# Two groups of 32 array columns for the two matmuls of a sample's retention output

### Which function is being tuned?

```
S_t = gamma * S_{t-1} + k_t v_t^T        # state, 256 x 512 for each head and sample
o_t = q_t S_t                            # 1 x 512
o_t = o_t * rsqrt(mean(o_t^2) + eps)     # norm of the head
out = silu(g_t) * o_t
```

### Which lines change?

`sample_o` gives its second matmul the array columns 32 to 63 (`tile_position=(0, 32)`) and PSUM partitions 32 to 47 of bank 3, where both had used columns 0 to 31 and partitions 0 to 15. Each half is now an accumulation of 16 matmuls of its own. At the end of a head the two partial sums are added: ScalarE copies the second from PSUM to a new SBUF buffer `sos` (`o_copy_s`), VectorE adds the first to it there (`sample_sum`), and the square and the gate read `sos` where they had read bank 3. `sos` lies where `SG[2]` of the next stage lies, so ScalarE waits for the last gate before it writes `SG[2]`. VectorE's `sample_gate` moves behind `go` of its chunk, and ScalarE's `o_square_s` behind `v_evac`. The numbers and shapes of TensorE's instructions and their order stay as they were.

```diff
@@ pe_program
             if b == 0:
-                if due(gos_ok, h):
-                    eng.wait_ge(gos_ok, h)
+                if due(so_sum, h):
+                    eng.wait_ge(so_sum, h)
             for hf in range(2):
-                ins = eng.matmul(PS[0:NS, 3, :], qsel[:, hf, b, :], SDb[n % 2][:, hf, :],
-                                 start=(b == 0 and hf == 0), stop=(b == NCH - 1 and hf == 1))
+                ins = eng.matmul(PS[32 * hf:32 * hf + NS, 3, :], qsel[:, hf, b, :], SDb[n % 2][:, hf, :],
+                                 start=(b == 0), stop=(b == NCH - 1), tile_position=(0, 32 * hf))
             ins.then_inc(so_full, 1)
@@ act_program
+        def o_copy_s(h):
+            if due(so_full, 16 * (h + 1)):
+                eng.wait_ge(so_full, 16 * (h + 1))
+            if due(gos_ok, h):
+                eng.wait_ge(gos_ok, h)
+            eng.copy(out=sos[0:NS, :], in_=PS[32:32 + NS, 3, :]).then_inc(so_hi, 1)
@@ o_square_s
-            eng.activation(out=sq[0:NS, :], in_=PS[0:NS, 3, :], func=AF.Square, scale=DV ** -0.5, accum_out=stat[0:NS, 8:9]).then_inc(os_sq, 1)
+            eng.activation(out=sq[0:NS, :], in_=sos[0:NS, :], func=AF.Square, scale=DV ** -0.5, accum_out=stat[0:NS, 8:9]).then_inc(os_sq, 1)
@@ the loop of act_program
             if c == 1 and h > 0:
-                o_square_s(h - 1)
+                o_copy_s(h - 1)
             if n + 1 < N:
                 v_evac(n + 1)
+            if c == 1 and h > 0:
+                o_square_s(h - 1)
@@ behind the loop
         a_sig(1)
+        o_copy_s(3)
         o_square_s(3)
+        if due(gos_ok, 4):
+            eng.wait_ge(gos_ok, 4)
         a_sig(2)
@@ dve_program
+        def sample_sum(h):
+            if due(so_hi, h + 1):
+                eng.wait_ge(so_hi, h + 1)
+            TT(out=sos[0:NS, :], in0=PS[0:NS, 3, :], in1=sos[0:NS, :], op=ALU.add).then_inc(so_sum, 1)
@@ sample_gate
-            STT(out=gos[0:NS, :], in0=PS[0:NS, 3, :], scalar=stat[0:NS, 8:9], in1=sgs[0:NS, :], op0=ALU.mult, op1=ALU.mult).then_inc(gos_ok, 1)
+            STT(out=gos[0:NS, :], in0=sos[0:NS, :], scalar=stat[0:NS, 8:9], in1=sgs[0:NS, :], op0=ALU.mult, op1=ALU.mult).then_inc(gos_ok, 1)
@@ the loop of dve_program
             if n > 0:
                 sample_state(n - 1)
+            if c == 1 and h > 0:
+                sample_sum(h - 1)
...
-            if c == 1 and h > 0:
-                sample_gate(h - 1)
...
             STT(out=go[n % 2], in0=PS[:, 6, :], scalar=stat[:, 4 + n % 4:5 + n % 4], in1=sg[n % 3], op0=ALU.mult, op1=ALU.mult).then_inc(go_ok, 1)
+            if c == 1 and h > 0:
+                sample_gate(h - 1)
             if qk_slot(n) is not None:
                 rotary(m + 1, qk_slot(n))
```

More of the change, by code:

```diff
@@ L186, in build_program @@
     ksv = view(TMf, 25088, [256], BF16); qsel = view(TMf, 25600, [2, 16, 16], BF16)
+    sos = view(TMf, 26624, [DV], F32)
     XB = [view(GTf, 33024 + 4096 * i, [D], F32) for i in range(3)]
@@ L228, in build_program @@
     ksv_ok = sem("ksv_ok"); ksel_ok = sem("ksel_ok"); qsel_ok = sem("qsel_ok"); skv_full = sem("skv_full"); sst = sem("sst")
-    sd_bf = sem("sd_bf"); so_full = sem("so_full"); os_sq = sem("os_sq"); os_ve = sem("os_ve"); os_rs = sem("os_rs")
+    sd_bf = sem("sd_bf"); so_full = sem("so_full"); so_hi = sem("so_hi"); so_sum = sem("so_sum"); os_sq = sem("os_sq"); os_ve = sem("os_ve"); os_rs = sem("os_rs")
     gos_ok = sem("gos_ok"); gos_t = sem("gos_t"); gos_ev = sem("gos_ev")
@@ L742, in g_evac, with o_square_s @@
             eng.activation(out=sg[n % 3], in_=PS[:, 2, :], func=AF.Silu).then_inc(g_ev, 1)
-        def o_square_s(h):
+        def o_copy_s(h):
             if due(so_full, 16 * (h + 1)):
                 eng.wait_ge(so_full, 16 * (h + 1))
+            if due(gos_ok, h):
+                eng.wait_ge(gos_ok, h)
+            eng.copy(out=sos[0:NS, :], in_=PS[32:32 + NS, 3, :]).then_inc(so_hi, 1)
+        def o_square_s(h):
+            if due(so_sum, h + 1):
+                eng.wait_ge(so_sum, h + 1)
             if due(os_sq, h):
@@ L1108, in dve_program @@
         a_mul(1)
+        sample_sum(3)
         sample_gate(3)
```

### What does the profiler show before the change?

How to read it: one execution, slowest core, us unless ns; L and a number is a source line. 1 busy time by engine, 2 the same in 40 slices (tenths; PEclk the granted TensorE clock), 3 DMA queues, 4 the chain that set the end, 5 groups by cost and what they waited for, 6 DMA issues and landing times.

```text
span 1561.1 us, 23353 instructions; the slowest of 8 cores (1553.8 to 1561.1 us)
## 1 busy us (share of the span) xinstructions
PE 1476.4 (95%) x7960; PEld 728.5 (47%) x7960; DVE 705.9 (45%) x850; ACT 516.9 (33%) x913; POOL 239.6 (15%) x442
## 2 busy tenths in 40 slices
PE   2789999999999999999999989999999999999997
PEld 1334434344444434555555445545554555455543
DVE  1556666666665763111246654455224221322246
ACT  2357455445455454111244521145110111011122
POOL 2223122222222221000123310022000000000011
PEclk9999999999999999999999999999999999999999
DMA  9489679868867778341220083053143330330013
GB/s 187 112 191 234 160 174 197 208 176 168 205 185 186 184 189 195 47 62 21 39 34 12 1 133 58 1 140 97 35 59 49 55 55 6 49 55 1 1 61 157
DMA packets 136852, 163.05 MB, mean 104 GB/s; under 512 B 39264, under 2 KB 94944, under 8 KB 136736
## 3 DMA queue, kind: packets, MB, share of 16 engines
q1 hardware_dynamic: 84816, 114.71, 25.8%
q0 software_dynamic: 51488, 46.66, 22.1%
q10 hardware_dynamic: 432, 0.18, 0.1%
HBM read 155.63 MB, written 44.17 MB: 128 GB/s over the span
## 4 chain that ended last, share of the span: by engine, by line
PE 90%; DMA 2%; issue 2%; DVE 2%; ACT 2%; POOL 1%; SPq 0%; ACTq 0%; POOLq 0%; DVEq 0%
PE PS L316 14%; PE PS L700 10%; PE PS L685 10%; PE PS L689 10%; PE PS L309 7%; PE PS L377 7%; PE PS L641 4%; PE PS L365 4%; PE PS L604 3%; PE PS L598 3%; PE PS L545 3%; PE PS L559 3%; DMA GT<-xp 2%; PE PS L478 2%; PE PS L399 2%
## 5 line engine op out<-in xcount | busy, mean ns | idle before, releaser
L316 PE MATMUL PS<-W,XT 128*128 128x512 bf16 (+1 forms) x1088 | 258.5, 381 | 0.8 <-ACT TM L742 0.7
L1244 DVE TENSOR_TENSOR MT<-PS,TM 128x384 bf16<-128x384 f32 (+2 forms) x110 | 64.6, 587 | 238.7 <-PE PS L689 235.1
L685 PE MATMUL PS<-XT,W 128*128 128x384 bf16 (+2 forms) x880 | 171.5, 338 | 0.3 <-ACT XT L936 0.3
L689 PE MATMUL PS<-XT,W 128*128 128x384 bf16 (+2 forms) x880 | 171.5, 338 | 0.0
L948 ACT ACTIVATE TM<-PS 128x384 f32<-128x384 f32 (+2 forms) x110 | 56.7, 516 | 346.1 <-PE PS L685 284.7
L700 PE MATMUL PS<-W,MT 128*128 128x512 bf16 (+1 forms) x748 | 162.3, 379 | 0.0
L316 PEld LDWEIGHTS PS<-W,XT 128*128 128x128 bf16 (+1 forms) x1088 | 101.8, 98 | 111.0 <-issue 9.3
L309 PE MATMUL PS<-XT,W 128*128 128x384 bf16 (+2 forms) x640 | 124.3, 350 | 3.5 <-ACT XT L728 3.5
L1319 POOL TENSOR_TENSOR stat<-stat,cstt 128x1 f32<-128x1 f32 (+1 forms) x119 | 25.3, 213 | 623.9 <-ACT TM L820 311.2
L377 PE MATMUL PS<-GT,W 128*128 128x384 bf16 (+2 forms) x640 | 118.2, 338 | 0.0
L689 PEld LDWEIGHTS PS<-XT,W 128*128 128x128 bf16 x880 | 86.1, 98 | 67.4
(11 more groups left out here) (117 smaller groups left out, 1866.6 us busy)
## 6 DMA issues: line engine op xcount, KB each, us to landing
MT<-st_in SPq DMA_DIRECT2D x64, 512.0 KB, 5.4
rss<-MT SPq DMA_DIRECT2D x64, 512.0 KB, 4.0
W<-w_in POOLq DMA_DIRECT2D x16, 1024.0 KB, 13.9
W<-w_ffn_in POOLq DMA_DIRECT2D x10, 1024.0 KB, 13.7
GT<-xp SPq DMA_DIRECT2D x16, 512.0 KB, 9.4
TM<-xp SPq DMA_DIRECT2D x16, 512.0 KB, 3.5
yp<-TM SPq DMA_DIRECT2D x16, 512.0 KB, 2.7
TM<-cs SPq DMA_DIRECT2D x12, 384.0 KB, 5.0
```

What stands on the lines that cost most here:

```text
L316: ins = eng.matmul(PS[0:e - a, bank, :], XT[:, kc, a:e], w[:, kc, :], start=(kc == 0), stop=(kc == 7))
L685: ins = eng.matmul(PS[:, pr[0], 0:e - a], w[:, kc, (fl % 4) * 128:(fl % 4 + 1) * 128], XT[:, kc, a:e], start=(kc == 0), stop=(kc == 7))
L689: ins = eng.matmul(PS[:, pr[1], 0:e - a], w[:, kc, (fl % 4) * 128:(fl % 4 + 1) * 128], XT[:, kc, a:e], start=(kc == 0), stop=(kc == 7))
L1244: TT(out=MT[:, un[2], a:e], in0=PS[:, pr[1], 0:e - a], in1=SL[gi % 3][:, 0:e - a], op=ALU.mult).then_inc(f_done, 1)
```

### How long did it take before?

| | |
|---|---|
| median of 3 runs | 1563.55 us (1562.97 to 1563.77) |
| the profiled execution | 1562.69 us |
| its span on the slowest core (core 5) | 1561.1 us |
| spans of the eight cores | 1553.8 to 1561.1 us |
| TensorE busy | 1476.4 us, 95% |
| VectorE, ScalarE, GpSimd busy | 45%, 33%, 15% |
| chain that ended last | TensorE 90% |

### What did the forecast say?

The prediction took TensorE as the bound, busy 1476.4 of 1561.1 us. Pairs -11.0, ends of heads +3.9 and behind the loop +0.6 gave -6.5, so 1563.55 becomes 1557.0 us; range 1552.0 to 1561.5, about 0.86.

### Faster or slower?

About level: a run takes 0.49% less time than it did.

| | before | after |
|---|---|---|
| median of 4 runs | 1563.66 us (1562.97 to 1564.70) | 1556.12 us (1555.62 to 1556.39) |
| ratio, 95% interval | | 0.9951 (0.9934 to 0.9968) |
| span of the profiled execution, slowest core | 1561.1 us | 1554.8 us |
| chunks 16 to 62, median of the cores | 385.85 us | 380.30 us |
| scores of chunk 63 to the first matmul of merge unit 8 | 36.44 us | 36.59 us |

The account below looks back on a forecast made before the run.

Parts of the forecast that it names:

- The overlap: In `sample_o`, the second matmul, in its own column group, no longer starts 0.22 us after the first.
- rival 1: The `sample_o` pairs do not overlap; no gain, only the new waits: +4.0, 1567.6 us; chance 0.08.
- Its size: Second `sample_o` matmul starts 0.03 us after the first, gaining 0.19 a pair; 58 pairs give 11.0.
- rival 2: In `sample_o`, the second weight load waits for the first matmul: +9.8, 1573 us; chance 0.03.
- The room ahead of `v_proj`: Between L742's end and `v_proj`, 0.37 less a 0.14 handoff leaves 0.23 us free, so 0.19 fits.
- rival 3: Gain capped by a 0.25 handoff ahead of `v_proj` (1561.0 us) or a 0.09 column-group gap (1560.5); chance 0.15.
- The pairs ahead of a wait: In the first head, pairs ahead of TensorE's waits give nothing; 58 of 64 pairs count.
- The end of a head: The longer chain from copy to rotary makes the k transposes wait 1.3 us, three times: 3.9 us lost.
- rival 4: The end of a head stays hidden, with no wait: -11.0 to -12.5, 1551.5 to 1552.6 us; chance 0.10.
- Behind the loop: After the last chunk, the `gos` transposes (L386) wait for the later gate: 0.6 us lost.
- The sum: Over the kernel, pair gain, head-end waits and the loss behind the loop: -11.0 + 3.9 + 0.6 = -6.5 us.
- The total: For the whole kernel, the median goes from 1563.55 to 1557.0 us (-0.42%).

Follow-up runs that it names:

- experiment 1: The changed kernel, but both matmuls of a sample share one column group (even samples 0 to 31, odd 32 to 63), so no overlap: 1564.96 us.
- Experiment 6: The changed kernel, but each sample's outer product leaves out its second matmul: 1554.24 us.
- Experiment 5: The changed kernel plus norm swap, later gate, last head's `gos` transposes moved between the fourth unit's halves, and the `v_proj` weights wait put before the scores: 1553.14 us.
- Experiment 7: The kernel of Experiment 5, but the pair of sample 10 of the first head stays in one column group: 1551.44 us.
- Experiments 2 to 4: The changed kernel with, in turn, the prompt's norm ahead of the samples' (1553.87 us), the gate moved to chunk `c == 2` (1554.94), and both moves (1551.28).
- Experiment 3: The changed kernel with only the samples' gate moved, from ahead of rotary to chunk `c == 2`: 1554.94 us.
- experiment 2: The changed kernel with the prompt's norm ahead of the samples' at a head's end, the gate left in place: 1553.87 us.
- experiment 8: The kernel of Experiment 7, with the samples' 16-row v and g projections split by output columns into two column groups of 256: 1545.18 us.

### Why was the prediction right, and where its steps missed?

**The overlap** (against rival 1): right. It is shown by the row of 0.39 and by experiment 1, where the same kernel without it is 2.8 us slower than before.

**Its size.** The step took 0.03 between the two starts, from the small transposes; it is 0.004, and a pair gives 0.213, not 0.19. Over the 47 chunks that is 1.1 us more. The Trainium skill ("TensorE: Matmul & The Clock Gate", Part 3 on packing small matmuls by row and column tiling) gives about 4 ns for each further tile, and the trace agrees with 0.003 to 0.004. The same part says that weight loads overlap running matmuls only where the row groups differ (rival 2). The trace does not agree: both matmuls use all 128 rows, the second load starts 0.001 to 0.002 after the first matmul has started, and the second matmul 0.004 after the first, which leaves no room for a load in between.

**The room ahead of `v_proj`** (against rival 3): right in the ordinary chunks, and tighter than the text put it, as the pair took 0.213 and not 0.19. Where `v_proj` waits, the handoff is 0.144, as read from chunk 1; in the ordinary chunks of after 0.154 to 0.156 lie between, so hardly any room is left. Experiment 6 shows that it ends 0.014 behind what the pair took. The rival's 0.25 held in three chunks, 15, 31 and 47, where `v_proj` waits for two semaphores: it starts 0.25 after the evacuation there, and the pair gives 0.12. Experiment 5 supports the two semaphores as the reason: with the other wait moved away, the 0.25 became 0.154 in all three. The prediction took the same room for every chunk from 16 on, and that step missed these: the spacing of 0.37 did stand in them too, but only 0.12 of it was free.

**The pairs ahead of a wait**: right where the count named them. Chunks 5, 8, 9 and 11 took the same to 0.01 (7.72 and 11.12). Of the two ahead of the prompt tile nothing can be read: chunk 3, where TensorE waits for it, takes from 9.5 to 15.6 on the cores before and from 9.2 to 13.9 after. What it did not see is chunk 12: the pair's gain lengthened a wait from 1.29 to 1.50 on all eight cores, and on some of them, not on all, the granted clock then fell to about 0.5 for 3.4 us. Experiment 7 ties the fall to the pair; why one core falls and another does not stays open.

**The end of a head** (rival 4): the wait came, in its place and by its chain, but the size was off. Taken was 1.3 each, 3.9 in all; it was 1.20, 1.10 and 1.19, 3.5 in all (0.98 + 0.21, and so on). Of the chain from copy to rotary, taken as 5.91 and measured as 5.63, the sum (0.68 for 0.74) and its two handoffs (0.10 and 0.09 for 0.15 each) account for 0.16, and the second root of GpSimd (0.86 behind the first, not 1.04) for 0.18; the samples' root took 0.06 longer to start. The 1.04 was misread: the row of before has 0.16 of idle time in it, in which GpSimd waited for ScalarE's `o_sq`. Now `o_sq` is done in time, and the second root only queues behind the first. Experiments 2 to 4 show the mechanism: undo either part of the chain and the wait shrinks or goes. Experiment 3 gives back 1.74 us and experiment 2 3.04 of the 3.5; both together give 3.61.

**Behind the loop**: 0.6 taken, 0.58 measured in experiment 1, and 0.53 shows as TensorE's wait. Experiment 5 gives 0.58 back. After the change 0.15 is lost there, as two pairs stand in this stretch.

**The sum.** For chunks 16 to 62 the working gives 47 x 0.19 - 3.9 = 5.0 gained; it was 5.55. The pairs gave 1.1 more and the end of a head cost 0.4 less, and 0.9 was lost in chunks of which nothing was foreseen: 31 and 47, and 33, 40 and 54. That the sum came so close is in part luck, since these misses nearly cancel. Chunks 33 and 40 are long because the gate's evacuation at the end of 32 and 39 starts late. TensorE and ScalarE there, chunks 32 and 33 of after:

```profile
344.07 1.89 PE L317 MATMUL PS<-W,XT 128*128 128x512 bf16 x8
...
346.39 0.60 ACT L743 ACTIVATE TM<-PS 128x512 bf16<-128x512 f32 x1 [3.60 <-PE PS L317]
...
347.14 1.89 PE L317 MATMUL PS<-W,XT 128*128 128x512 bf16 x8
```

L743 starts 0.43 after the gate projection's end (345.96), where 0.15 is usual, and `v_proj` waits for it: 0.28 late less the 0.01 of room is the 0.27 that the chunk loses (0.213 + 0.054). It is at the same two chunks on all eight cores; in the 64 chunks of before no such start was over 0.16 late. It came with experiment 1 too, so it comes with the edited programs and not with the overlap. In chunk 54 it is another instruction of ScalarE: L814 starts 2.56 after the chunk's scores on all eight cores, where the same instruction (L806) started at 2.28 before, again 0.28 late. In experiment 8, whose programs were edited once more, all three are gone, and L827, the same instruction, is 0.28 late in chunk 61 on all eight cores. So the late starts stand at fixed places of a program and move when it is edited. What makes them was not tried, and the cause is open.

**The total.** The three stretches give 5.55 + 1.5 - 0.15 = 6.9 and the spans of the slowest cores 6.3, for 6.5 forecast; the medians give 7.5. The slowest core of after is one of the four on which the clock fell in chunk 12, which took 10.50 there and 8.81 on the cores that did not fall. Two stretches that the change leaves alone blur every total. What lies ahead of chunk 0 took 58.9 before and 60.2 after (medians of the cores). What lies behind merge unit 8 took 929.0 to 930.2 on the cores before and 929.8 to 931.1 after, and in the run of experiment 7 from 928.2 to 933.7, longest on the two cores with the most time at a lower granted clock. That is more than some of the effects above, so the readings go by chunks. A slip in rival 4 bears on nothing else: 1563.55 - 12.5 is 1551.1, not 1551.5.

### What carries over to other kernels?

Two matmuls with 16 output rows each, that stream different data, can share a time slot in two column groups: at 512 columns a whole stream of 0.21 us goes for each pair, and at 256 columns (experiment 8) half of the time goes as well. Look first for work that can be cut by output columns, since that needs no sum; where the reduction is cut, the sum lands on the engines that hold the norm behind it, and it belongs behind the work that TensorE is fed by. Then look at the next producer: here the room was 0.227 against 0.213. A pair that stands ahead of a wait gives nothing, and at one place here the longer wait was followed by a fall of the granted clock.

### What was not expected of the hardware?

- The second stream of a pair starts 0.004 us after the first, at 512 columns and all 128 rows, with the gaps of 0.09 at the change of tile size unchanged.
- The first instruction behind two waits starts some 0.10 later than behind one: 0.251 against 0.154 after the evacuation; waiting for the weights ahead of the scores gave 0.096 of it back in all three chunks, and two of the three became as much shorter.
- A wait of TensorE of 1.50 us instead of 1.29 was followed by 3.4 us at a granted clock near 0.5 on 2 to 5 cores of eight, and at 1.29 on none of the eight in the four profiles that have it. In experiment 6 the wait is 1.72, and 4 cores fell.
- Late starts of 0.28 us on ScalarE, at the same three places of the program on all eight cores (chunks 32, 39 and 54), in a kernel whose code around them is the same as before; in experiment 8 they are gone and one stands in chunk 61.
